# First two token blocks of an encoder layer's input projection reordered on five engines

**Trace summary.** One profiled execution on the slowest core, in us unless ns is written; L12 is line 12 of the kernel. 1 busy time (PEld: TensorE's weight loads), 2 busy tenths in 40 slices (PEclk: granted clock), 3 DMA queues, 4 the chain that ended last, 5 costly groups with the idle time before them and its releaser, 6 DMA issues. The chain is left out here.

```text
span 695.2 us, 12072 instructions; the slowest of 8 cores (690.7 to 695.2 us)
## 1 busy us (share of the span) xinstructions
PE 654.6 (94%) x4652; PEld 608.2 (87%) x4652; DVE 362.8 (52%) x743; ACT 362.7 (52%) x642; POOL 366.7 (53%) x317
## 2 busy tenths in 40 slices
PE   4997999999999997999998999899999999999995
PEld 3887798888889995888888897899999999999994
DVE  4558563474344492268525665376555555232443
ACT  5567555547416552323115775467666666544553
POOL 3854004005004464353221651586998888899882
PEclk9999899999999998899999999799999999999997
DMA  7663105400002354124747940664777666577551
GB/s 164 180 170 81 26 8 117 120 1 1 0 1 59 88 136 114 56 78 119 195 124 223 245 124 1 164 183 113 197 206 184 182 182 180 168 202 200 135 152 61
DMA packets 124289, 85.89 MB, mean 124 GB/s; under 512 B 3524, under 2 KB 116036, under 8 KB 123716
## 3 DMA queue, kind: packets, MB, share of 16 engines
q1 hardware_dynamic: 124232, 85.12, 46.6%
HBM read 80.12 MB, written 4.98 MB: 122 GB/s over the span
## 5 line engine op out<-in xcount | busy, mean ns | idle before, releaser
L156 POOL TENSOR_TENSOR w_lo<-w_raw,w_hi 128x512 fp32r<-128x512 f32 (+1 forms) x216 | 261.8, 1243 | 128.8 <-ACT w_hi L149 128.2
L149 ACT ACTIVATE w_hi<-w_raw 128x1024 fp32r<-128x1024 f32 (+1 forms) x108 | 106.4, 988 | 77.9 <-PE inp_pF L78 38.6
L76 PE MATMUL rest_pF<-rest_x_hi,w_hi 128*128 128x258 f32 (+1 forms) x416 | 118.7, 285 | 2.4 <-POOL w_lo L156 1.0
L78 PE MATMUL rest_pF<-rest_x_hi,w_lo 128*128 128x258 f32 (+1 forms) x416 | 117.2, 282 | 0.0
L77 PE MATMUL rest_pF<-rest_x_lo,w_hi 128*128 128x258 f32 (+1 forms) x416 | 117.1, 281 | 0.0
L1263 POOL TENSOR_TENSOR all_mixed<-all_mixed 128x512 f32<-128x512 f32 x28 | 41.9, 1497 | 104.0 <-ACT all_mixed L693 104.0
L76 PEld LDWEIGHTS rest_pF<-rest_x_hi,w_hi 128*128 128x128 f32 x416 | 78.4, 188 | 3.6 <-DVE rest_x_lo L1969 1.3
L77 PEld LDWEIGHTS rest_pF<-rest_x_lo,w_hi 128*128 128x128 f32 x416 | 78.8, 189 | 0.1
L78 PEld LDWEIGHTS rest_pF<-rest_x_hi,w_lo 128*128 128x128 f32 x416 | 78.6, 189 | 0.0
L76 PE MATMUL rest_pF<-rest_act_hi,w_hi 128*128 128x256 f32 x176 | 48.6, 276 | 0.0
L77 PE MATMUL rest_pF<-rest_act_lo,w_hi 128*128 128x256 f32 x176 | 48.6, 276 | 0.0
(11 more groups left out here) (323 smaller groups left out, 1815.7 us busy)
## 6 DMA issues: line engine op xcount, KB each, us to landing
w_raw<-w_ffn_up SPq DMA_DIRECT2D x44, 512.0 KB, 5.6
w_raw<-w_in SPq DMA_DIRECT2D x20, 512.0 KB, 5.1
all_early<-xT SPq DMA_DIRECT2D x32, 256.0 KB, 5.2
w_raw<-w_ffn_down SPq DMA_DIRECT2D x16, 512.0 KB, 4.9
w_raw<-w_out SPq DMA_DIRECT2D x8, 512.0 KB, 8.1
w_raw<-w_ple_gate SPq DMA_DIRECT2D x8, 512.0 KB, 4.5
zA<-inp_stage SPq DMA_DIRECT2D x8, 416.0 KB, 5.9
w_raw<-w_ffn_down SPq DMA_DIRECT2D x8, 384.0 KB, 5.0
```

The costliest lines, as they stand in the source:

```text
L76: nc.tensor.matmul(out, w_hi(k), x_hi(k), start=start and k == 0, stop=False)
L78: last = nc.tensor.matmul(out, w_lo(k), x_hi(k), start=False, stop=stop and k == kt - 1)
L149: self.nc.scalar.activation(self.slot(0, n)[:, 0:kt, :], self.raw[:, n % RAW, 0:kt, :], ACT.Copy).then_inc(self.upper, 1)
L156: self.nc.gpsimd.tensor_tensor(self.slot(1, n)[:, ks, :], self.raw[:, n % RAW, ks, :], f32(self.slot(0, n)[:, ks, :]), ALU.subtract).then_ ...
```

**Starting point.**

| what | value |
|---|---|
| median of 3 runs | 716.49 us (698.64 to 765.27) |
| the profiled execution | 696.94 us |
| its span, slowest core (core 2) | 695.2 us (cores 690.7 to 695.2) |
| PE busy | 654.6 us, 94% of the span |
| DVE, ACT, POOL busy | 362.8, 362.7, 366.7 us |
| mean granted clock of the cores | 0.975 to 0.982 |

**Task.**

```python
a = rmsnorm(h, g_mix[i])
z = a @ w_in[i]
qk = jax.nn.silu(causal_dwconv(z[..., M_Q:M_V], w_qk_conv[i], b_qk_conv[i]))
...
mi = z[..., M_I:M_F] + b_igate[i]
mf = z[..., M_F:A_Q] + b_fgate[i]
mh = mlstm_chunkwise(mq, mk, mv, mi, mf)
```

**Change tried.** Five edits, all in the first two blocks. (1) The small table and weight slice 0 are loaded from ACT's queue; SP starts with x 0, x 1 and weights 1, and the large table comes behind these. PE runs 14 products of `ones` before the first data, and slice 0 goes in three passes over the four heads, the first of which needs only the hi parts (`first_step`). (2) `sum_squares(0)` moves ahead of slice 7's key products and `spread_roots(0)` behind them; two square buffers take turns. (3) Of block 0's `turn_k`, heads 2 and 3 move into block 1's keys. (4) Block 1's keys fill four banks (`key_bank_of`), the third and fourth of which wait for block 0's last values to be copied out; `sum_squares(1)` moves from the middle of head 0 to the middle of head 2, `spread_roots(1)` to the middle of head 3. (5) ACT and DVE get lists of their own for block 1: ACT rounds all of block 1's x first and squares it later, and the four key banks are emptied behind the root, two ahead of `weigh_values(0)`, two behind; block 1's convolutions follow in its values, with `turn_k(1, h)` behind rounds 2, 3, 5 and 6.

```diff
-TURN_AFTER = [(5, 6, 7)] + [(0, 1, 3, 5)] * (BLOCKS - 1)
+TURN_AFTER = [(5, 7), (2, 3, 5, 6)] + [(0, 1, 3, 5)] * (BLOCKS - 2)
...
+        def key_bank_of(b, h):
+            return h if b < 2 else h % 2
...
+            def warm_up(n):
+                for _ in range(n):
+                    nc.tensor.matmul(pG[:, 0:P], ones[:], ones[:], start=True, stop=True)
+            def first_step():
+                pe.wait_ge(x_rounded, 1)
+                pe.wait_ge(wk_rounded, 1)
+                for h in range(H):
+                    nc.tensor.matmul(pF[:, h], wk[0][:, 0, h * P:(h + 1) * P], x_hi[0][:, 0], start=True, stop=False)
+                pe.wait_ge(x_split, 1)
...
+                pe.wait_ge(wk_split, 1)
...
                 for k in range(KD + 2):
-                    if k < KD:
+                    if k == KD - 1:
+                        sum_squares(0)
+                    if k == KD:
+                        spread_roots(0)
+                    if 0 < k < KD:
...
-                    if k == KD:
-                        sum_squares(0)
...
-                spread_roots(0)
...
             def keys(b, h):
-                pe.wait_ge(k_emptied, n - 1)
+                if b == 1 and h >= 2:
+                    pe.wait_ge(v_emptied, 2 * TOK - H + h + 1)
+                else:
+                    pe.wait_ge(k_emptied, n - 1)
...
-                        if h == 0:
-                            sum_squares(1)
                         if h == 1:
                             sum_ahead(0)
+                        if h == 2:
+                            sum_squares(1)
+                        if h == 3:
+                            spread_roots(1)
...
+            warm_up(8)
+            pe.wait_ge(x_loaded[0], 32)
+            warm_up(6)
             first_products()
...
                     keys(b, 0)
-                    if b == 1:
-                        spread_roots(1)
-                        turn_k(0, H - 1)
-                    else:
+                    if b > 1:
                         sum_ahead(b - 1)
                     keys(b, 1)
                     turn_max(b - 1)
+                    if b == 1:
+                        turn_k(0, 2)
                     keys(b, 2)
                     spread_max(b - 1)
+                    if b == 1:
+                        turn_k(0, 3)
                     keys(b, 3)
```

More of the change, by code:

```diff
@@ L829, in _ @@
             tap(1)
-            round_next(1)
+            round_x(1, 1)
+            round_x(1, 2)
             v_to_sbuf(0, 3)
-            round_next(2)
+            round_x(1, 3)
             silu(0)
+            v_to_sbuf(0, 4)
+            round_x(1, 4)
             silu(1)
-            v_to_sbuf(0, 4)
-            round_next(3)
             v_to_sbuf(0, 5)
             k_to_sbuf(0, 0)
+            round_x(1, 5)
+            round_x(1, 6)
+            v_to_sbuf(0, 6)
+            round_x(1, 7)
             tap(2)
-            round_next(4)
-            v_to_sbuf(0, 6)
+            squares(1, 0)
+            squares(1, 1)
+            v_to_sbuf(0, 7)
             k_to_sbuf(0, 1)
             tap(3)
-            round_next(5)
+            squares(1, 2)
+            softplus_of(0)
+            for k in (3, 4, 5):
+                squares(1, k)
             silu(2)
-            round_next(6)
-            round_next(7)
-            v_to_sbuf(0, 7)
+            silu(3)
+            for k in (6, 7):
+                squares(1, k)
             k_to_sbuf(0, 2)
-            silu(3)
-            softplus_of(0)
+            round_x(2, 0)
+            round_x(2, 1)
+            k_to_sbuf(0, 3)
             roots_out(1)
+            weights_of(0)
+            for k in (2, 3, 4):
+                round_x(2, k)
+            tap(H)
+            tap(H + 1)
             for b in range(1, BLOCKS):
@@ L856, in _ @@
                     softplus_of(b - 1)
-                for h in range(H):
+                for h in range(H if b > 1 else 0):
                     if h < 2:
@@ L869, in _ @@
                     v_to_sbuf(b, s)
+                    if b == 1 and s == 0:
+                        for k in range(5, KD):
+                            round_x(b + 1, k)
+                    if b == 1 and s in (1, 2):
+                        silu(n + s - 1)
                     if s in TURN_AFTER[b]:
                         k_to_sbuf(b, TURN_AFTER[b].index(s))
-                    if s < 2:
+                    if b == 1 and s in (2, 3):
+                        tap(n + s)
+                    if b == 1 and s in (4, 5):
+                        silu(n + s - 2)
+                    if b > 1 and s < 2:
                         tap(n + 2 + s)
-                    elif s < 4:
+                    elif b > 1 and s < 4:
                         silu(n + s)
```

87 lines of the change are left out of this document (55 added, 32 removed).

**Forecast.** PE, busy 94% of the span, was taken as the bound through its own list. Gains of 3.4 + 1.3 + 5.2 + 0 = 9.9 from 696.94 gave 687.0 us; forecast's own range 683 to 691, 8 in 10: 682.5 to 698.

**After the run.** Run time went down by 1.5%.

The changed kernel took 686.78 us (median; 686.18 to 705.65), the kernel before 698.64 beside it (697.22 to 765.27): a ratio of 0.9845 (95% interval 0.9823 to 0.9867), 1.55% faster, by the measure of 2% no change of class. The forecast was 687.0. The profiled execution took 686.48 us, 10.46 less than the one of before. In eight of the experiments cores 4 to 7, or all cores in the later part of the span, ran at a lower clock in every execution, so stages are compared on cores 0 to 3 up to block 3's values, where the granted clock was as in the other runs, and for those eight a time is given, if at all, as the mean span of cores 0 to 3 (median of the executions) beside that of the kernel before on the same chip.

The account below looks back on a forecast made before the run.

Parts of the forecast that it names:

- First products: Start up to block 0's third value round, edits 1 and 2: 3.4 us gained, 2.9 to 4.1.
- The saving of 0.68 and 0.45: Before PE's first product: one DVE subtraction less (0.68) and x one place sooner in SP's list (about 0.45).
- this wait: Block 0's slice 4: PE catches up with its data and waits for the slice, which hides the half pace.
- limit on PE's gain, 1.74 us: At slice 4, ready at 21.39, begun at 23.13: PE gains at most 1.74 us unless the transfer comes sooner.
- The root's new place: Block 0's spreading: root there at 35.8, PE at 35.7, so they almost meet and 1.06 idle us go.
- Block 0's values: Edit 3: the third transposition's 0.87 wait and 0.41 leave; 1.3 us gained, the 0.41 returning in block 1's keys.
- Block 1's keys: Edit 4: the 2.50 wait, slow sums (0.89) and slow matmuls (2.22) go, 0.41 comes: 5.2 us gained.
- margin of 1.8 us at the sums: Block 1's keys: PE at the sums at 72.1, the squares' last add over at 70.3.
- its step on the squares: Block 1's sums: moved squares come in time; called wrong if PE waits at these sums.
- my chain: ACT and POOL before block 1's sums: gates 57.5, two table loads, softplus to 61, five squares with adds to 70.3.
- Block 1's values: Edit 5: from +1.0 to -1.5 us, taken as 0, a block that keeps its stop.
- the slower rival: Block 1's values: moved convolutions make new stops, 5.6 us each if the clock drops; 698 to 709 us, chance 0.08.

Follow-up runs that it names:

- the root late: Changed kernel with block 0's sums and spread back in their late places: start 0.9 us longer, block 0's values 0.4, 1.3 in all; no total time given.
- the start alone: Kernel before plus only the loads on ACT's queue, the warm-up and block 0's sooner sums and spread: ratio 0.9971.
- one buffer: Changed kernel with one buffer for the squares instead of two, each square waiting for the add before it: ratio 0.9963.
- two buffers alone: Kernel before with a second buffer for the squares and nothing else: cores 0 to 3 took 688.3 us against 695.1, 0.990.
- squares early: Changed kernel with block 1's squares back in ACT's work during block 0's values, each right behind its rounding: ratio 0.9875.
- second run without the start: Changed kernel without warm-up, loads on SP, block 0's sums and spread late, run again: cores 0 to 3 took 685.9 us against 695.1 before.

**Why the prediction was right, point by point.**

That the sum was met (9.9 against 10.5 measured in the profiled executions) is in part luck, since its terms were not: two were too large, one was half of what it measured, and one was missing.

**First products, 3.4 predicted, 2.4 measured** (the third value round itself comes 2.5 us sooner in the mean of eight cores, 3.1 on core 2, and from -0.1 to 4.8 from core to core). The saving of 0.68 and 0.45 ahead of PE's first product isn't seen: that product came at 8.63 in the mean, at 8.67 before, though on core 2 at 8.12 instead of 9.16. The step that failed is "the half pace at the start (warmed or not) disappears behind this wait". There is no such wait on core 2, and none over 0.2 us on the others: slice 4 was ready before PE took it in both kernels, which the earlier trace rows say as well, since a step of 3.51 with no idle time in it is PE's own pace. What I took for a limit on PE's gain, 1.74 us, was slack. Of the 2.4, the warm-up is some 1.4, the earlier root 0.9 (and 0.4 in the next stage), and the loads 0.3 at most, inside the scatter. The Trainium skill says that starting DMAs from several engines saves only the issuing time, which is usually small ("DMA: Bandwidth & Descriptors", "Issuing engines are not separate DMA queues"); the 0.3 agree. The root's new place did meet PE: no wait at the spreading on seven of the eight cores, as worked out, and 0.28 on core 3.

**Block 0's values, 1.3 predicted, 2.4 measured.** The term was the turn's wait of 0.87 and its 0.41, and both are gone. Beside them the root's new place gives 0.4 here (18.45 with the root late), and a wait of 0.2 for ACT's copies of values is gone. The other 0.5 no run sets apart; a part of it is what PE needs to start again behind a wait (at the turn 1.15 us from start to start, for 0.87 of wait and 0.12 of pace). I counted the moved squares only where they went to: where they came from, they would have made PE wait 1.6 us in the new order.

**Block 1's keys, 5.2 predicted, 3.9 measured (4.5 on core 2).** The mechanism is right: no stop, full clock. But edit 4, to which I gave it, doesn't do it alone. On cores 0 to 3 this stage takes 31.13 before, 28.49 with the second buffer alone, 30.82 with all of the change but that buffer, and 26.90 with both: 2.6 for the buffer, 0.3 for the new order, 4.2 together. The size: the same stop of 2.5 us left block 1's keys at 28.6, 30.05 or 31.5 us from core to core, so it cost 28.6 - 26.9 = 1.7 without the clock, where I had 2.50 - 0.41 = 2.1 (the changed kernel has stops of its own there, 0.60 for the maximum and 0.16 at the sums, where 0.24 for the maximum stood before), and the clock added 1.45 or 2.9 (nothing on two cores of the start alone), where I had 0.89 + 2.22 = 3.1 from one core that had the dearest case.

The margin of 1.8 us at the sums was not there; 0.16 of a wait was, on every core, so by the prediction's own sign its step on the squares was wrong, if by little. ACT and POOL in the changed kernel, core 2:

```profile
60.36 0.22 ACT L792 ACTIVATE inp_softplus<-inp_gates 128x16 f32<-128x16 f32 x1 [1.96 <-DVE inp_lf L1036]
...
63.42 0.22 ACT L796 ACTIVATE inp_softplus<-inp_softplus 128x16 f32<-128x16 f32 x1
63.54 0.61 ACT L728 ACTIVATE inp_square<-all_early 128x512 f32<-128x512 f32 x1
...
66.26 1.28 ACT L762 ACT_TABLE_LOAD   x1
```

```profile
69.31 1.28 POOL L1337 TENSOR_TENSOR all_mixed<-all_mixed 128x512 f32<-128x512 f32 x1 [0.94 <-ACT all_mixed L728]
70.73 1.29 POOL L1337 TENSOR_TENSOR all_mixed<-all_mixed,inp_square 128x512 f32<-128x512 f32 x1
```

The softplus came at 60.36 instead of 57.5, because ACT waits for DVE's gates, and ended at 63.6 instead of 61; a third table load and the two SiLUs, which stand between the squares, were left out of my chain. The last add ended at 72.0, not at 70.3. That adds of 1.29 instead of 1.73 made up for most of it is luck of the sum. One buffer shows what the next microsecond costs: the stop, and the clock behind it.

**Block 1's values, 0 predicted, 0.3 measured.** The right number of two that cancel: the second buffer saves 1.96 (two buffers alone), and the rest of the change costs 1.7 of it (29.70 against 31.38): by this difference the moved convolutions, which no run moves alone, as the slower rival said in kind; a later place for two turns gives 1.0 back. Its stops of 0.7 and 0.4 never reached the clock (granted 1.00 from 85 to 115 us on cores 0 to 3). Each add holding a tap for its whole time, as the rule of the Trainium skill would have it at its hardest ("SBUF — State Buffer", "Who interferes with whom"), would have brought 12.1 us; three taps took 2.32 us alone and 5.19 beside POOL's adds of 1.56, so 2.9 for the head that lost most, and PE waited 1.2 in the whole stage:

```profile
89.61 2.32 DVE L1017 SCALAR_TENSOR_TENSOR inp_conv<-all_z_room,all_consts,inp_conv 128x512 f32<-128x512 f32 x3
...
100.50 5.19 DVE L1017 SCALAR_TENSOR_TENSOR inp_conv<-all_z_room,all_consts,inp_conv 128x512 f32<-128x512 f32 x3
```

**Block 2's values, no term, 2.0 measured.** The step that failed is the sentence "behind block 1 PE's list and everything that feeds it are the same as before". The second buffer is used by the squares of every block; the waits of 4.6 us on ACT stood in the trace of before, in two blocks, and I looked at ACT only around block 1's keys.

**What holds.** In these kernels a lead at block 3's values reached the end of the span. Over eight cores of one profiled execution each, 2.0 became 2.5 us (one buffer), 8.5 became 9.1 (squares early) and 11.0 stayed 10.9 (the change); over cores 0 to 3, 6.0 became 6.9 (two buffers alone) and 9.1 became 9.2 (second run without the start). Why some got 0.5 to 0.9 us more behind it, I have not settled.

**What to carry to other kernels.**

When an engine runs its list in order, the price of a wait is paid by whoever needs one of its next instructions: a buffer shared by ACT and POOL stopped PE at a SiLU that has nothing to do with it. When an edit changes a shared resource, list all its users over the whole span, and look at what their waits hold back, also on engines that are far from busy. Where a step repeats with no idle time, its engine is the bound, however close its data come. A sum that is met is no proof of its terms; stage lengths over several cores test them, read core by core, since one core with a slower clock moves a mean.

**What the runs showed of the hardware that was not expected.**

The granted clock's answer to one and the same stop differs by core. After 2.5 us of waiting at the sums, block 1's keys took 28.6 us (granted clock 1.00 throughout, which is 2.4 GHz), 30.05 or 31.5 us, in steps of 1.45, in the kernel before and in the one with the start alone. Behind the stop the windows of 5 us have means of 0.66 (30.03 us, core 1 with the start alone), of 0.88 and 0.78 (30.06, core 0 before) or of 0.68 and 0.64 (31.45, core 2 before), so a part was run at 1.2 GHz. From 65 to 70 us, cores 0 and 1 with the start alone:

```profile
65.00:70.00 5.00, 4.38 (x22) 3.51 (x23) 3.03 (x8) 2.82 (x5) 1.54 (x2) 1.00 0.65 131
65.00:70.00 5.00, 5.00 (x19) 4.05 (x19) 2.18 (x9) 3.21 (x5) 1.02 (x1) 0.66 0.49 144
```

With stops of 0.9, 0.9 and 1.3 us in the same stretch (two buffers alone) no window of cores 0 to 3 fell under 1.00, and the keys took 28.47 to 28.50: nearly as much waiting in sum (3.3 against 3.6 us with the turns and the maximum), none of the clock's price.
